# Four tiles of x ahead of the first weight chunk, and v of tiles 0 to 3 computed chunk by chunk, in an eight-core hybrid decoder layer

### What is the reference?

```python
def mixer_layer(x, p_l, ...):
    h = rms_norm(x, norm_pre)
    proj = h @ w_in                                   # 1024 x 5120
    u, v, g_sg, x_lru, g_lru = jnp.split(proj, [D_SG, 2 * D_SG, 3 * D_SG, 3 * D_SG + D_LRU], axis=-1)
    z = rms_norm(v.reshape(B, T, SG_HEADS, SG_HEAD_DIM), sg_norm.reshape(SG_HEADS, SG_HEAD_DIM))
    s = chunk_spatial_mix(z, sg_w, sg_b).reshape(B, T, D_SG)
    y_sg = u * s * jax.nn.silu(g_sg)
    xc, new_conv = causal_conv(x_lru, conv_buf, conv_w, conv_b)
    hseq, new_h = rg_lru(xc, h0, lru_wa, lru_ba, lru_wx, lru_bx, lru_lambda)
    y_lru = hseq * jax.nn.silu(g_lru)
    g_a, g_b = jnp.split(jax.nn.sigmoid(h @ w_merge + b_merge), 2, axis=-1)
    merged = g_a * (y_sg @ w_branch_sg) + g_b * (y_lru @ w_branch_lru)
    x = x + rms_norm(merged @ w_out, norm_post)
    x = x + jax.nn.sigmoid(x @ w_ple_gate + b_ple_gate) * (p_l @ w_ple)
    return x, new_conv, new_h, z.reshape(B, T, D_SG)
```

### What was edited?

- The queue of x: tiles 0 to 3 are issued at once, as before; tiles 4 to 7 wait until chunks 0, 2, 4 and 6 have landed.
- GpSimd no longer issues chunks 0 and 1 as its first act, and 2 to 5 behind the identity: chunks 0 and 1 follow the reciprocal root of tile 0, chunk 2 that of tile 1, chunk 3 that of tile 2, and chunks 4 to 7 that of tile 3.
- TensorE: v of tiles 0 to 3 for chunks 0 to 3 goes chunk by chunk (`v_chunk`), with 128 columns per matmul. Before, chunks 0 and 1 for tiles 0 and 1 went so, and the rest of these units had 256 columns per matmul. The identity matmuls were 16 ahead of tile 0's transposes, 8 behind them and 16 behind tile 1's; they become 16 behind tile 0's and 16 behind tile 1's.
- The order of units, groups, squares and norms follows; the copy of the pre-norm row from PSUM to SBUF, which the norm of tile 2 waits for, now stands behind the square of tile 3.

```diff
--- before.py
+++ after.py
@@ -39,15 +39,15 @@
             "ma": C0 + 4 * c, "mb": C0 + 4 * c + 1, "sg": C0 + 4 * c + 2, "lr": C0 + 4 * c + 3, "o": O0 + c}[kind]
 
 
-V_UNITS = [((0, 0), (1, 0)), ((2, 0), (3, 0)), ((0, 1), (1, 1)), ((2, 1), (3, 1)), ((4, 0), (4, 1)), ((5, 0), (5, 1)),
-           ((0, 2), (1, 2)), ((2, 2), (3, 2)), ((6, 0), (6, 1)), ((4, 2), (5, 2)), ((7, 0), (7, 1)), ((6, 2), (7, 2)),
-           ((0, 3), (1, 3)), ((2, 3), (3, 3)), ((4, 3), (5, 3)), ((6, 3), (7, 3))]
+V_UNITS = [((0, 0), (1, 0)), ((2, 0), (3, 0)), ((0, 1), (1, 1)), ((2, 1), (3, 1)), ((4, 0), (4, 1)), ((0, 2), (1, 2)),
+           ((2, 2), (3, 2)), ((5, 0), (5, 1)), ((4, 2), (5, 2)), ((0, 3), (1, 3)), ((2, 3), (3, 3)), ((6, 0), (6, 1)),
+           ((4, 3), (5, 3)), ((7, 0), (7, 1)), ((6, 2), (7, 2)), ((6, 3), (7, 3))]
 V_UNITS += [((t, 2 * h), (t, 2 * h + 1)) for t in range(8, NT) for h in range(2)]
 NV = len(V_UNITS)
 
 
-S_GROUPS = [((), 0), ((), 1), ((), 2), ((), 3), ((), 4), ((0,), 5), ((1,), 6), ((2, 3), 7), ((4, 5), 8), ((6, 7), 9), ((8, 9), 10),
-            ((10, 11), 11), ((12, 13), 12), ((14, 15), None)]
+S_GROUPS = [((), 0), ((), 1), ((), 2), ((), 3), ((), 4), ((0, 1), 5), ((2, 3), None), ((), 6), ((4, 5), None), ((), 7),
+            ((6, 7), None), ((), 8), ((8, 9), 9), ((10, 11), 10), ((12, 13), 11), ((14, 15), 12)]
 S_GROUPS += [((2 * t, 2 * t + 1), t + 5 if t + 5 < NT else None) for t in range(8, NT - 2)]
 S_GROUPS += [((no,), None) for no in range(NV - 4, NV)]
 X_GROUP = {x: g for g, (vs, x) in enumerate(S_GROUPS) if x is not None}
@@ -61,7 +61,7 @@
 
 def v_column(no):
 
-    return 2 if no < 2 else 2 * (no % 2)
+    return 2 * (no % 2)
 
 
 def v_last(qs, tiles):
@@ -87,7 +87,7 @@
     take("npre", [0, 1])
     take(("T", 0), [t_bank(0)])
     take(("T", 1), [t_bank(1)])
-    ahead = {0: (2, 3), 2: (4,), 3: (5,), 6: (6,), 8: (7,), 11: (8,)}
+    ahead = {0: (2, 3), 2: (4,), 5: (5,), 8: (6,), 11: (7,), 14: (8,)}
     for no in range(NV):
         take(("v", no), [(no + 4) % 6])
         if no >= 15 and no % 2:
@@ -471,6 +471,22 @@
                 if at:
                     i.then_inc(pe_v, 1)
 
+            def v_chunk(c, first, last):
+
+                wait_chunk(c)
+                for t in range(first, last):
+                    no = 2 * (c // 2) + t // 2
+                    at = (t % 2) * 256 + (c % 2) * 128
+                    if c % 2 == 0 and t % 2 == 0:
+                        wait_empty(te, ("v", no))
+                    if c == 0:
+                        wait_hT(te, t)
+                    for k in range(KC):
+                        i = mm(psA[:, BANKS[("v", no)][0], at:at + 128], lhsT=hT[:, k, t * 128:(t + 1) * 128], rhs=ring[:, c, k, :],
+                               start=(k == 0), stop=(k == KC - 1), skip_group_check=True)
+                    if c % 2 and t % 2:
+                        i.then_inc(pe_v, 1)
+
             def v_pair(no):
                 v_quarter(no, 0)
                 v_quarter(no, 1)
@@ -537,40 +553,34 @@
             te.wait_ge(d_norms, 16)
             norm_row("npre", 0)
             te.wait_ge(pool_id, 1)
+            transposes(0)
             warm(16)
-            transposes(0)
-            warm(8)
             transposes(1)
             warm(16)
-            for s in range(2):
-                wait_chunk(s)
-                for at in range(2):
-                    wait_hT(te, at)
-                    for k in range(KC):
-                        i = mm(psA[:, BANKS[("v", 0)][0], at * 256 + s * 128:at * 256 + (s + 1) * 128], lhsT=hT[:, k, at * 128:(at + 1) * 128],
-                               rhs=ring[:, s, k, :], start=(k == 0), stop=(k == KC - 1), skip_group_check=True)
-            i.then_inc(pe_v, 1)
+            v_chunk(0, 0, 2)
             transposes(2)
+            v_chunk(0, 2, 3)
             transposes(3)
-            v_pair(1)
-            v_pair(2)
+            v_chunk(0, 3, 4)
+            v_chunk(1, 0, 4)
+            v_chunk(2, 0, 4)
             transposes(4)
-            v_pair(3)
+            v_chunk(3, 0, 4)
+            v_half(4)
+            v_pair(5)
             transposes(5)
-            v_half(4)
-            v_half(5)
             v_pair(6)
+            v_half(7)
+            v_pair(8)
             transposes(6)
-            v_pair(7)
-            v_half(8)
+            v_pair(9)
+            v_pair(10)
+            v_half(11)
             transposes(7)
-            v_pair(9)
-            v_half(10)
-            v_pair(11)
+            v_pair(12)
+            v_half(13)
+            v_pair(14)
             transposes(8)
-            v_pair(12)
-            v_pair(13)
-            v_pair(14)
             v_pair(15)
             for t in range(8, NT):
                 if t + 1 < TDMA:
@@ -737,37 +747,37 @@
             square_x(1)
             copy_hT(0)
             square_x(2)
+            square_x(3)
             act(out=npre, in_=psA[:, 0:2, :].rearrange("p a b -> p (a b)"), func=AF.Copy)._wait_ge(dve_xn, 2).then_inc(act_npre, 1)
-            square_x(3)
             copy_hT(2)
             square_x(4)
             square_v(0)
-            square_x(5)
             square_v(1)
             copy_hT(4)
-            square_x(6)
+            square_x(5)
             square_v(2)
             square_v(3)
-            square_x(7)
+            square_x(6)
             square_v(4)
             square_v(5)
+            copy_hT(6)
+            square_x(7)
+            square_v(6)
+            square_v(7)
             square_x(8)
-            square_v(6)
-            copy_hT(6)
-            square_v(7)
-            square_x(9)
             square_v(8)
             square_v(9)
+            square_x(9)
+            square_v(10)
+            square_v(11)
             square_x(10)
-            square_v(10)
-            copy_hT(8)
-            square_v(11)
-            square_x(11)
             square_v(12)
             square_v(13)
-            square_x(12)
+            copy_hT(8)
+            square_x(11)
             square_v(14)
             square_v(15)
+            square_x(12)
             for t in range(8, NT):
                 square_v(2 * t)
                 square_v(2 * t + 1)
@@ -1020,29 +1030,29 @@
             norm_x(4)
             norm_x(5)
             norm_v(0)
+            norm_v(1)
             copy_hT(5)
-            norm_x(6)
-            norm_v(1)
-            norm_x(7)
             norm_v(2)
             norm_v(3)
-            norm_x(8)
+            norm_x(6)
             norm_v(4)
             norm_v(5)
+            norm_x(7)
+            norm_v(6)
+            norm_v(7)
+            norm_x(8)
             copy_hT(7)
             norm_x(9)
-            norm_v(6)
-            norm_v(7)
-            norm_x(10)
             norm_v(8)
             norm_v(9)
-            norm_x(11)
+            norm_x(10)
             norm_v(10)
             norm_v(11)
-            norm_x(12)
+            norm_x(11)
             norm_v(12)
             copy_hT(9)
             norm_v(13)
+            norm_x(12)
             norm_v(14)
             norm_v(15)
             for t in range(8, NT):
@@ -1290,8 +1300,6 @@
                 ge.wait_ge(pool_ms, next(n_ms))
                 ge.tensor_tensor(out=smalls[0:n, c0 + 2 * stride:c0 + 2 * stride + w], in0=mean, in1=nhalf[0:n, 0:w], op=ALU.pow).then_inc(done, 1)
 
-            refill(0)
-            refill(1)
             ge.memset(ident[:], 0.0).then_inc(pool_mask, 1)
             ge.wait_ge(pool_mask, 1)
             ge.affine_select(out=ident[:], in_=ident[:], compare_op=ALU.not_equal, fill=1.0, base=0, pattern=[[-1, 128]],
@@ -1302,21 +1310,25 @@
                 n = rows(V_UNITS[vs[0]][0][0] if vs else x)
                 rstd(pool_rs, act_ss, squares_upto(g), scol(g) + c0, n, 256, EPS, w=2 * len(vs) + (x is not None), stride=5)
 
-            for i in range(2, 6):
-                refill(i)
             ge.wait_ge(dve_const, 1)
             rstd_group(0)
+            refill(0)
+            refill(1)
             rstd_group(1)
-            refill(6)
-            refill(7)
-            for g in range(2, 14):
+            refill(2)
+            rstd_group(2)
+            refill(3)
+            rstd_group(3)
+            for i in range(4, 8):
+                refill(i)
+            for g in range(4, V_GROUP[16]):
                 rstd_group(g)
             for t in range(8, NT):
                 if t < NT - 2:
-                    rstd_group(t + 6)
+                    rstd_group(V_GROUP[2 * t])
                 else:
-                    rstd_group(2 * t - 9)
-                    rstd_group(2 * t - 8)
+                    rstd_group(V_GROUP[2 * t])
+                    rstd_group(V_GROUP[2 * t + 1])
                 if t in (8, 9):
                     refill(t)
                 if t == 13:
@@ -1360,7 +1372,10 @@
             sp.dma_start(out=norm_rows, in_=norms[:, 0:D]).then_inc(d_norms, 16)
             load_x(0)
             load_x(1)
-            for t in range(2, 8):
+            load_x(2)
```

(3 more changed lines are left out.)

### What does the profiler show before the change?

How to read it: one execution, slowest core, us unless ns; L and a number is a source line. 1 busy time by engine, 2 the same in 40 slices (tenths; PEclk the granted TensorE clock), 3 DMA queues, 4 the chain that set the end, 5 groups by cost and what they waited for, 6 DMA issues and landing times.

```text
span 702.2 us, 10492 instructions; the slowest of 8 cores (700.9 to 702.2 us)
## 1 busy us (share of the span) xinstructions
PE 688.7 (98%) x3896; PEld 338.2 (48%) x3896; DVE 443.0 (63%) x532; ACT 358.4 (51%) x567; POOL 89.6 (13%) x178
## 2 busy tenths in 40 slices
PE   5999999999999999999999999999999999999997
PEld 4774444444444444444444444444444444444443
DVE  2577784889889898989992331412413266666565
ACT  3777447686858677686772112021021136555653
POOL 4234701010010101010101011010110111000100
PEclk9999999999999999999999999999999999999999
DMA  8997284040412304040468140430412699666634
GB/s 191 269 239 104 41 133 61 1 61 1 60 23 40 51 11 62 1 60 1 61 96 196 28 60 2 61 53 8 61 18 43 104 168 209 161 156 185 160 102 145
DMA packets 45523, 61.13 MB, mean 87 GB/s; under 512 B 26977, under 2 KB 27297, under 8 KB 45090
## 3 DMA queue, kind: packets, MB, share of 16 engines
q0 software_dynamic: 12240, 25.20, 25.0%
q1 hardware_dynamic: 33234, 35.27, 19.3%
HBM read 69.91 MB, written 9.72 MB: 113 GB/s over the span
## 4 chain that ended last, share of the span: by engine, by line
PE 89%; DVE 5%; DMA 4%; ACT 1%; issue 1%; POOL 0%; SPq 0%; DVEq 0%; POOLq 0%; ACTq 0%
PE psA L487 59%; PE psA L675 8%; PE psA L663 8%; PE psA L453 5%; DMA ylru<-xin 4%; PE psA L691 2%; PE psA L495 2%; PE psA L521 2%; PE psA L469 1%; PE psA L509 1%; DVE S L1103 1%; DVE mg L1156 1%; DVE mg L1065 1%; DVE S L1101 1%; DVE S L1111 0%
## 5 line engine op out<-in xcount | busy, mean ns | idle before, releaser
L487 PE MATMUL psA<-hT,ring 128*128 128x512 bf16 x1536 | 339.4, 379 | 0.0
L487 PEld LDWEIGHTS psA<-hT,ring 128*128 128x128 bf16 x1536 | 148.7, 98 | 176.7 <-issue 0.4
L1281 POOL DMA_DIRECT2D ring<-wst x80 | 43.0, 549 | 423.0 <-PE psA L533 214.0
L870 ACT ACTIVATE S<-psA,hb 128x1024 f32<-128x1024 f32 x16 | 17.8, 1115 | 120.0 <-PE psA L487 116.4
L1065 DVE SCALAR_TENSOR_TENSOR mg<-mg,pv 128x1024 f32<-128x1024 f32 x48 | 61.6, 1283 | 6.2 <-ACT mg L788 5.1
L663 PE MATMUL psA<-ring,mg 128*128 128x512 bf16 (+1 forms) x272 | 61.2, 379 | 0.3 <-DVE zy L1212 0.3
L675 PE MATMUL psA<-hT,zy 128*128 128x512 bf16 (+1 forms) x272 | 61.5, 379 | 0.0
L487 PE MATMUL psA<-zy,ring 128*128 128x512 bf16 x256 | 56.7, 379 | 0.4 <-ACT S L870 0.4
L487 PE MATMUL psA<-ylru,ring 128*128 128x512 bf16 x256 | 56.6, 379 | 0.0
L1188 DVE SCALAR_TENSOR_TENSOR tsg<-tsg,psA 128x128 f32<-128x128 f32 x8 | 2.3, 288 | 82.4 <-PE psA L495 82.3
L1212 DVE SCALAR_TENSOR_TENSOR zy<-psA,smalls,smp 128x1024 f32<-128x1024 f32 (+1 forms) x17 | 21.8, 1283 | 43.4 <-POOL smalls L1291 43.4
(11 more groups left out here) (128 smaller groups left out, 843.8 us busy)
## 6 DMA issues: line engine op xcount, KB each, us to landing
ring<-wst POOLq DMA_DIRECT2D x80, 256.0 KB, 7.6
yout<-ylru SPq DMA_DIRECT2D x16, 512.0 KB, 5.9
hT<-xin SPq DMA_DIRECT2D x15, 512.0 KB, 5.4
ylru<-xin SPq DMA_DIRECT2D x8, 512.0 KB, 15.8
mg<-xin SPq DMA_DIRECT2D x8, 512.0 KB, 17.2
hT<-wpg POOLq DMA_DIRECT2D x2, 1024.0 KB, 18.9
S<-pin POOLq DMA_DIRECT2D x1, 1056.0 KB, 10.8
wab<-wabx POOLq DMA_DIRECT2D x1, 512.0 KB, 6.8
```

The lines of the kernel that those rows point to most:

```text
L487: m = mm(psA[:, BANKS[key][h], :], lhsT=ring[:, i % NRING, k, :], rhs=src[:, k, c0:c0 + 512], start=(k == 0), stop=(k == KC - 1))
L870: act(out=ta(v), in_=pair(("ma", v)), func=AF.Tanh, scale=0.5, bias=HBMA(c))._wait_ge(pe_ma, v + 1).then_inc(act_ma, 1)
L1281: ge.dma_start(out=ring[:, i % NRING].rearrange("p k n -> p (k n)"), in_=wst[i]).then_inc(d_r[i % NRING], 16)
```

### How fast was the old version?

| | |
|---|---|
| time, median of 3 runs (lowest to highest) | 705.08 us (704.48 to 706.85) |
| span of the profiled execution, slowest core | 702.2 us (cores: 700.9 to 702.2) |
| TensorE matmul busy | 688.7 us (98%) |
| VectorE, ScalarE, GpSimd busy | 443.0, 358.4, 89.6 us |
| granted TensorE clock, mean of the cores | 0.997 to 1.000 |
| first 10 us: TensorE busy, DMA share, rate | 5.56 us, 0.72, 151 GB/s |
| 10 to 20 us | 7.29 us, 1.02, 246 GB/s |
| 20 to 30 us | 9.32 us, 1.04, 247 GB/s |
| 50 to 60 us | 10.00 us, 0.69, 83 GB/s |

### Did it help?

Change in run time: +0.83%.

The changed kernel took 711.55 us (median) beside 704.84 us for the kernel before on the same chip. One of its four runs took 742.22 us, with the cores of one die at a granted clock of 0.94 to 0.98, and such runs are left out of the ratios here, though not of the medians. The other three took 710.43 to 711.62 us: ratio of the mean times 1.0083, 95% interval 1.0065 to 1.0102, or 5.9 us slower (the medians differ by 6.7). The forecast was 702.6 us.

What follows compares the result with a forecast made beforehand. TensorE, busy 98% of the span, was taken as the bound, so only the opening counted: 2.9 us under the 27.97 us mark, plus 0.4 for a wait, less 0.8 for slow pace, gave 2.5 less, 702.6 us (range 700.7 to 705.8).

Steps and rivals of the forecast that it cites:

- The start: Opening: x of tile 0 lands near 5.2 us, its transposes start near 8.7, tile 2 is transposed at 15.5.
- ScalarE's chain: Before tile 2's norm: copy of tile 0, squares of tiles 2 and 3, norm row copy, about 1 us each, end near 14.1.
- The small matmuls: Chunk units of v: 128 columns take 55 ns each at later pace, so a unit of 32 costs 1.8 us, as with 256.
- Chunks 0 to 3 done at 25.1 us: TensorE in v: chunks 1 to 3 for four tiles and tile 4's transposes take 5.9 us, to 25.1.
- What is left after tile 5 costs the same as before: Rest of the kernel behind tile 5's transposes: only the opening can give or cost time, as TensorE is nearly without a gap.
- a mark of 28 us: Tile 5's transposes before the change: units 0 to 3 done, tiles 2 to 4 transposed, at 27.97 us; new order 2.9 under.
- 0.4 for a wait that would go: TensorE at 36 us: a wait of 0.4 us goes too.
- The 0.8 us set aside for a slow pace: Opening of v: 0.8 us taken off the gain for slow pace that lasts into the chunks.
- The way to the other side, 706.5 us: Waits for tiles 2, 3 keep TensorE slow, chunks 1 to 3 late: 4.2 us more, start gives 3; slower had 0.12.

Runs made afterwards that it cites:

- the kernel in which the copies of tiles 2 and 3 were covered: Changed kernel with ScalarE's two square moves and full gate, plus chunk 1 for tiles 0 and 1 between transposes of tiles 2 and 3: 709.61 us, ratio 1.0062.

### Why was the prediction wrong: the forecast ended its sum at tile 5, and took every later wait to be as before?

The main cause of the 5.9 us (0.83%) is the wait time of TensorE in the v stage, in two parts of different kind. One is built into the new lists: ScalarE copied tile 6, for which it sat idle 5.21 us, ahead of squares that were ready, and three waits of 1.51, 0.67 and 0.97 us followed on every core; with the squares of tiles 7 and 11 and of two units of v put ahead of the copies of tiles 6 and 8, and nothing else, the waits went and 2.3 us came back (ratio to the kernel before 1.0050 instead of 1.0083). The other is that x of tiles 4 and 5 lands after TensorE wants it, on the slowest core 3.52 us after, and that this core then ran for a while at the lower clock (0.63 and 0.68 granted in the stretches of 25 to 30 and 30 to 35 us). With the loads of tiles 4 to 7 let go one step earlier as well (tile 4 waits for no chunk, tiles 5 to 7 for chunks 0, 2 and 4) these waits were gone on all cores and another 0.25% came back (ratio 1.0025). The intervals of neighbouring steps overlap or touch, so the two sizes are less sure than their sum, from 1.0083 to 1.0025. The rest, some 1.8 us, is put down by one profile of that last kernel, and by no run of its own, to its slowest cores: the slowest waited 3.91 us for chunk 0 and ran at a granted clock of 0.50, while six cores ended at 700.3 to 701.9 us.

Core 2, the slowest of the changed kernel, against core 2 before, up to the start of the next stage (91.13 against 83.03 us, 8.1 later): the start of v gave 1.1; waits after it came to 8.8 us (1.21, 0.88, 3.52, 1.51, 0.67, 0.97) against 2.0 (0.67, 0.28, 1.07); the half clock cost 2.5 (tile 4's transposes 0.80 instead of 0.44, chunk 3 3.41 instead of 1.79, the unit behind 2.27 instead of 1.73), and before it had cost 0.75 in the first unit. That is 8.8 - 2.0 + 2.5 - 1.1 - 0.75 = 7.4 of the 8.1 us. (This is one core of one run, and the slowest; the 5.9 us are the whole kernel's, over all runs compared.)

Step by step:

- The start. The forecast had tile 0 transposed near 8.7 us, x of tile 0 landed near 5.2, and the norm of tile 2 held back by ScalarE's chain with its transposes at 15.5. The trace shows 9.3, 5.6 and 16.4 on the slowest core, 8.9 to 11.0 and 15.5 to 17.6 for the transposes over all. Near enough on the slowest core, up to a microsecond late, and some two late on another. ScalarE's chain ended at 14.4 us, where the forecast had 14.1. But chunk 0, said to land by then, was waited for until 15.52 us on that core (1.07 us), and tile 2's transposes stand behind it.
- The small matmuls. That 128 columns cost no more than 256 once the pace is full was right: 56 ns each, 1.79 us a unit against 1.75. The Trainium skill, "TensorE: Matmul & The Clock Gate", section "Part 1: The HAM clock gate", tells of two clock levels, 1.2 GHz when the engine has been idle and 2.4 when it has been busy; the trace agrees, with 107 and 56 ns for the same matmul of 128 columns.
- Chunks 0 to 3 done at 25.1 us. This step failed first by more than a microsecond. It took x of tile 4 to be there when wanted, in a queue that now waits for chunk 0 (tile 4 was issued at 15.35 us). On four cores TensorE didn't wait for it, and the work was done at 26.4 to 28.0 us; on the slowest core the tile's square started at 24.17 us, TensorE idled 3.52 us, and the work was done at 32.1. The sum had no term for x of tile 4, though its gate stood in the diff.
- What is left after tile 5 costs the same as before. This step failed most, and it wasn't even written as a step: the sum closed at a mark of 28 us and carried the difference to the end, plus 0.4 for a wait that would go. From the end of chunk 3 to the next stage the changed kernel took 58.8 to 62.0 us over the cores, where the kernel before took 54.9 to 55.9 from tile 5's transposes, with the same work left. Of this 3.2 us are the three waits built in by ScalarE's list, and on five cores 0.94 to 2.44 us a wait for tile 5. The Trainium skill, "PSUM — Partial Sum Buffer", section "Engine vs sequencer instructions", says that the queues of ScalarE, VectorE and GpSimd are strict FIFO; the trace agrees, with the 5.21 us of idle in front of a copy while a square of x that had landed stood behind it.
- The clock. The 0.8 us set aside for a slow pace was a term for the start, which wasn't needed: on seven cores the first 16 matmuls of v ran at 56 ns each. What came was a fall of the clock in the middle of the stage, after idle time: 2.5 us on the slowest core, 1.6 on two others (72 matmuls in 5.8 us instead of 4.2), nothing on the rest.
- The way to the other side, 706.5 us, named waits for tiles 2 and 3, slow pace and late chunks (its terms, 4.2 more and 3 less, add up to 706.3). Waits and pace were real, late chunks were not its main part; without x of tile 4 and the waits behind tile 7 it stopped 5 us short.

Both halves of the change are losses taken alone: the new times of issue for x and the chunks, with the old order of work on the engines, took 709.0 us (ratio 1.0075), the new order of work with the old times of issue 714.4 (1.0151). Taking the gate out of the changed kernel, so that no tile of x waits for a chunk, made it 715.1 (1.0151), because chunk 0 came some 2.5 us later and all cores fell to the lower clock, at least for a part of 20 to 30 us. The Trainium skill, "DMA: Bandwidth & Descriptors", section "Issuing engines are not separate DMA queues", says that transfers started by different engines run on the same 16 DMA engines and interleave; the runs agree, as 2 MB of x let go in SyncE's queue delayed a chunk in GpSimd's.

What stays open: why x and chunks land 2 to 4 us apart on cores that run the same program (in the changed kernel v started at 14.0 to 16.0 us, and the square of tile 4 at 20.5 us on one core and 24.2 on another), and so which core will be the slowest. The idle times of 0.4 to 1.7 us between the second and third matmul of tile 4's first unit of v, on three cores, have no releaser in the trace, and their cause stays open too.

### What carries over to other kernels?

When a start is reordered, follow every engine's in-order list to the point where the old and the new order meet again, which here was past 60 us, not 28: a copy that waits for TensorE must not stand ahead of work whose data are there. In a stage where the DMA engines are busy all the time, earlier for one tile is later for another; write down for each tile when it lands and when it is wanted, and take the slowest core, not the median one. Before filling a gap, see whether the next wait is for a transfer: covering 1.5 us of fixed waits ahead of one gained nothing.

### What did the runs show of the hardware that was not expected?

- After long idle times TensorE ran at a lower granted clock in the five-us stretches with and behind them (0.63 and 0.68 with 3.52 us of idle, 0.50 behind 5.00 us), and some cores fell after shorter ones in a row: one waited 1.96 us for chunk 0 and 1.21 and 0.87 us soon after, and stood at 0.50 from 20 to 25 us. Others did not fall: core 0 of the changed kernel kept 1.00 with 2.45 us of idle, and three cores of the kernel in which the copies of tiles 2 and 3 were covered kept it with 3.03, 3.15 and 3.44 us. Matmuls of 128 columns took 107 ns at the lower clock instead of 56; on core 2 of the changed kernel, 5.6 us of waits up to tile 4 were followed by 2.5 us lost so.
- The granted clock doesn't tell of the slow start: on core 1 before it reads 1.00 from 15 to 20 us, while 32 matmuls of 128 columns took 98 ns each and 16 ahead of them 107.
- In one run of one program two cores ended 4 to 6 us after the other six. They had waited 3.91 and 1.96 us for chunk 0 and run at a granted clock of 0.50 from 20 to 25 us; the other six had waited 0 to 1.67 us for it, and five of them kept 1.00.
